# Order of the steps in the slots of an RWKV-7 layer: features between the two directions, the scan's part behind both

### Which function is being tuned?

```python
def step(S, inp):
    w_t, k_t, v_t, kk_t, kka_t = inp[:5]
    S = (S * w_t[:, :, None, :]
         - jnp.einsum('bhij,bhj->bhi', S, kk_t)[..., None] * kka_t[:, :, None, :]
         + v_t[..., None] * k_t[:, :, None, :])
    y = jnp.einsum('bhij,bhj->bhi', S, inp[5]) if emit else None
    return S, y
# for d, reverse in enumerate((False, True)): context tokens first, then the 512 tokens
# y = readout(ys[0] + ys[1], r, k_sum, v, g, ...)
```

### Which lines change?

In each slot the order of calls was: direction 0's inverse step, the scan's part, direction 1's inverse step, the features, the readout. It becomes: direction 0's inverse step, the features, direction 1's inverse step, the scan's part, the readout. No instruction is added or taken away; the same loop orders all engines.

```diff
                 for k in range(PREP_STEPS):
                     if t < groups:
                         e["prep"](t, 0, k)
+                    for what, d, i in FEATURES[t % GROUPS].get(k, ()):
+                        if t // GROUPS + 1 < PAIRS:
+                            e["feature"](t // GROUPS + 1, what, d, i)
+                    if t < groups:
+                        e["prep"](t, 1, k)
                     if t > 0 and k in SCAN_AT:
                         s, part = divmod(SCAN_AT.index(k), 3)
                         e["scan"](t - 1, s, part)
-                    if t < groups:
-                        e["prep"](t, 1, k)
-                    for what, d, i in FEATURES[t % GROUPS].get(k, ()):
-                        if t // GROUPS + 1 < PAIRS:
-                            e["feature"](t // GROUPS + 1, what, d, i)
                     if t % GROUPS == 1 and t > GROUPS and k in READOUT:
                         e["readout"](t // GROUPS - 1, READOUT[k])
```

### Where does the old version spend its time?

The page is one execution under the profiler, slowest core; times in us unless marked ns, Lnnn a source line. Parts: engine busy times, 40 slices in busy tenths (PEclk is TensorE's granted clock), DMA queues, the critical chain, the costliest instruction groups (busy, mean ns, idle before and its releaser), DMA issues.

```text
span 5255.5 us, 60380 instructions
## 1 busy us (share of the span) xinstructions
PE 4967.9 (95%) x26352; PEld 2623.9 (50%) x26352; DVE 1667.7 (32%) x3376; ACT 1005.8 (19%) x2226; POOL 81.0 (2%) x79
## 2 busy tenths in 40 slices
PE   7998999996989999988999999989999999989998
PEld 4564555553446766663444344444444444444443
DVE  3153111116135666642000211373112321472112
ACT  1052000002035555531000100042000100151000
POOL 0000000000000000000000000020000000020000
PEclk9999999998988998979999999989999999989999
DMA  5300222211100000002212121211221221211220
GB/s 218 147 22 32 80 112 80 112 48 48 44 1 2 3 2 2 3 22 116 72 72 80 67 80 66 86 65 48 80 80 72 80 80 57 95 49 64 80 76 28
DMA packets 26855, 338.46 MB, mean 64 GB/s; under 512 B 3008, under 2 KB 3008, under 8 KB 6752
## 3 DMA queue, kind: packets, MB, share of 16 engines
q1 hardware_dynamic: 23904, 324.51, 16.5%
q0 software_dynamic: 2688, 10.09, 0.5%
HBM read 330.40 MB, written 4.19 MB: 64 GB/s over the span
## 4 chain that ended last, share of the span: by engine, by line
PE 87%; DVE 6%; ACT 4%; issue 2%; DMA 0%; SPq 0%; DVEq 0%; ACTq 0%
PE ps L909 71%; PE ps L1265 1%; PE ps L1196 1%; PE ps L1237 1%; PE ps L1248 1%; PE ps L1327 1%; PE ps L955 1%; PE ps L1186 1%; PE ps L936 1%; PE ps L1314 1%; PE ps L1311 1%; ACT arena L1498 1%; DVE rstd L1854 1%; PE ps L1071 1%; PE ps L1224 1%
## 5 line engine op out<-in xcount | busy, mean ns | idle before, releaser
L909 PE MATMUL ps<-arena 128*128 128x512 f32 (+2 forms) x9600 | 3765.2, 555 | 71.9 <-DVE arena L2165 30.0
L909 PEld LDWEIGHTS ps<-arena 128*128 128x128 f32 x9600 | 1819.9, 191 | 2004.8 <-issue 1571.5
L1625 ACT ACTIVATE square<-arena 128x512 f32<-128x512 f32 x88 | 55.4, 629 | 1250.7 <-DVE arena L2137 1250.7
L2044 DVE TENSOR_TENSOR arena<-ps,arena 128x512 f32<-128x512 f32 (+1 forms) x136 | 87.6, 644 | 645.2 <-PE ps L909 645.1
L2137 DVE TENSOR_TENSOR arena<-ps,rstd 128x512 f32<-128x512 f32 x88 | 60.9, 692 | 501.5 <-PE ps L909 501.4
L2056 DVE TENSOR_TENSOR arena<-arena,ps 128x384 f32<-128x384 f32 (+1 forms) x96 | 57.5, 599 | 499.0 <-ACT arena L1547 499.0
L1547 ACT ACTIVATE arena<-ps 128x384 f32<-128x384 f32 (+1 forms) x96 | 50.5, 526 | 797.5 <-PE ps L909 797.5
L2142 DVE TENSOR_TENSOR arena<-ps,arena 128x512 f32<-128x512 f32 x88 | 60.8, 691 | 403.0 <-PE ps L909 402.9
L1265 PE MATMUL ps<-arena 64*64 64x64 f32 x3072 | 129.0, 226 | 13.0 <-ACT arena L1668 12.5
L1417 ACT ACTIVATE square<-arena 128x768 f32<-128x768 f32 (+1 forms) x64 | 48.4, 757 | 473.1 <-PE ps L936 215.6
L1686 ACT COPY arena<-ps 128x256 f32<-128x256 f32 x240 | 87.7, 372 | 258.9 <-PE ps L1237 258.7
(11 more groups left out here) (274 smaller groups left out, 3602.8 us busy)
## 6 DMA issues: line engine op xcount, KB each, us to landing
arena<-in_panels SPq DMA_DIRECT2D x145, 2048.0 KB, 7.7
arena<-in_panels SPq DMA_DIRECT2D x9, 1536.0 KB, 6.4
arena<-in_bias POOLq DMA_DIRECT2D x8, 512.0 KB, 6.5
arena<-in_x_in SPq DMA_DIRECT2D x1, 3072.0 KB, 10.8
x_save<-arena POOLq DMA_DIRECT2D x1, 2048.0 KB, 7.5
arena<-x_save POOLq DMA_DIRECT2D x1, 2048.0 KB, 28.7
out_x<-arena SPq DMA_DIRECT2D x8, 256.0 KB, 2.2
arena<-in_mem_in POOLq DMA_DIRECT2D x1, 1024.0 KB, 30.5
```

Of the source, the lines that this page charges most:

```text
L909: ins = pe.matmul(dest, left(k), right(k), start=(k == 0), stop=(k == nk - 1))
L2044: dve.tensor_tensor(Y[:, c, a:b], bank, Y[:, c, a:b], ALU.add).then_inc(sem("tile_free"), one("tile_free"))
```

### What were the times without the change?

| | |
|---|---|
| time, median of 3 runs | 5259.2 us (5256.94 to 5259.67) |
| the profiled execution's own time | 5257.28 us, span 5255.5 us |
| PE (TensorE) busy over the span | 4967.9 us, 95% |
| DVE (VectorE) busy | 1667.7 us, 32% |
| ACT (ScalarE) busy | 1005.8 us, 19% |
| mean granted clock of TensorE | 0.958 |
| first and last matmul of line 1265 (a product of the inverse) | 1550.6 and 2320.8 us |

### What was expected?

TensorE was taken to set the pace in the 770 us of slots. Two losses of 3.5 us, a gain of 3.5 us and a memset-and-mask term near nothing summed to about 3 us slower: 5262 us, range 5243 to 5279.

### Faster or slower?

New time over old: 1.006, so slower.

| | before | after |
|---|---|---|
| time, median of 4 runs | 5258.07 us (5251.42 to 5259.67) | 5288.05 us (5285.99 to 5291.31) |
| ratio after to before, 95% interval | | 1.006 (1.0043 to 1.0077) |
| span of the profiled execution | 5255.5 us | 5285.7 us |

What follows compares the result with a forecast made beforehand.

Steps and rivals of the forecast that it cites:

- A long feature was to hold up direction 1's copy: In the slots: a long feature delays direction 1's copy, not direction 0's next; cover about one slot, most waits move.
- The copies in slot 3: Slot 3: VectorE's copies get a scan part as cover, worth about a quarter of their 13.8 us, 3.5 us less.
- The stall at the exponentials: Slots 12 and 13: the 2.81 us stall splits into about 1.3 and 2.0 us, 3.5 us more over 7 pairs.
- The square root in slot 4: Slot 4: square root and table load precede direction 1's copy without scan cover; 0.5 us in 7 pairs, 3.5 us.
- The wait for VectorE's memset: Before the scan's first part: this wait, 6.2 us in all, mostly goes.
- direction 1's longer wait for its masks: Slot 1: direction 1's products wait longer for masks, offsetting the shorter memset wait; about nothing net.
- the uncertain term: After the long stall: granted clock was 0.65 for 10 us, about 3.5 us lost per pair.
- the way to a faster kernel: Split stall no longer lowers the clock, giving back 3.5 us in 7 pairs: 5238 us; chance of faster 0.24.

### Why was the prediction wrong?

The forecast was 5262 us, 5243 to 5279, with no change as the likeliest case; the measured time was 5288.05 us, 30 us slower. The main cause is the place of the features ahead of direction 1's step: with the features alone moved the kernel took 5281.4 us against 5256.5 before, and with the scan's part alone moved it took 5245.5 us, 11 us faster. Of the features, those of a pair's third group weigh most: with them put back behind both directions and the scan, and the rest of the change kept, the kernel took 5249.7 us, level with before (0.998 to 1.000).

The features' place costs time in two ways: VectorE's copies for TensorE come late, and TensorE runs longer at half its clock. By TensorE's idle time alone the two parts of the change are alike, 12.7 us more with the features alone moved and 11.3 us with the scan's part alone. They part in the busy time of the same matmuls: 12.9 us longer with the features alone moved, 25.7 us shorter with the scan's part alone.

- **A long feature was to hold up direction 1's copy instead of direction 0's next one, with a cover that "is again about one slot", so that "most of the waits move rather than end".** This step failed. VectorE copies right products only in every third slot. Behind both copies, a feature of 0.95 us in a third group had until the next right product to run, and delayed no copy. Between the two copies it delays the second at once. TensorE's cover there was direction 0's transpose (0.44 us) and the scan's part of that slot, which is short in slots 6 and 9 and absent in slot 12. TensorE stood still for 0.62, 0.68 and 0.76 us in slots 7, 10 and 13, and the waits of transposes for VectorE's copies rose from 13.8 to 35.2 us. Averaged over six pairs, counting PE's gaps by the slot of each matmul, idle time in third groups rose from 0.67 to 3.29 us, or 2.6 us in each of 7 pairs: 18 of the 25.5 us of added idle time. Both parts of the change have a share in that: with the scan's part alone moved these groups were idle for 1.52 us, with the features alone 1.78 us. The features delay the copies, and the scan's part, moved away, no longer covers the wait. Counting the cover as a sum hid that it must fall in the very slots where the copies are late.
- **The copies in slot 3 were to get a scan part as cover, 3.5 us less.** Right only in third groups, where 0.18 us of idle time went; in second groups it rose from 0.18 to 0.41 us. It gave nothing net.
- **The stall at the exponentials was to split into about 1.3 and 2.0 us, 0.5 us more per pair.** It did split, into 1.06 and 1.48 us, but with the waits in the slots beside it the sum fell, from 3.7 us a pair to 2.7. The sign of this term was wrong: the wait for the running sums that stood ahead of direction 0's transpose (0.69 us) went as well. First groups as a whole were still idle for longer, 5.05 us against 4.28, as waits came up in slots 3, 10 and 11.
- **The square root in slot 4 was to cost 0.5 us per pair.** Direction 1's left product behind it waited for 0.08 us. A wait of 0.77 us came in slot 3 instead, where the sum of squares of the keys (L1323) now comes earlier and waits for ScalarE to free its bank of PSUM, where TensorE writes its results (4.6 us in all).
- **The wait for VectorE's memset was mostly to go, and direction 1's longer wait for its masks was to take that back.** The first fell only from 6.2 to 4.6 us, and the second (L1210) grew from nothing to 4.2 us: 2.6 us slower, where nothing net was forecast.
- **The clock was named as the uncertain term, put at nothing in the sum, with a gain of 3.5 us per pair as the way to a faster kernel.** The clock moved the other way: TensorE stood at half its clock for 212.0 us of the slots, against 187.9 before. An estimate of the cost: in the kernel before, the same 16 matmuls took 0.68 us at the full clock and 1.12 us at half (granted clock 1.00 from 1906 to 1910 us, 0.50 from 1974 to 1977.5 us):

```profile
1906.07 0.68 PE L1186 MATMUL ps<-arena 64*64 64x64 f32 x16
...
1974.35 1.12 PE L1186 MATMUL ps<-arena 64*64 64x64 f32 x16
```

So about 40% of the busy time at half clock is lost, and at most 50%, if work takes twice as long. Of that time there were 201.7 us, against 174.6 before, so the clock cost some 11 to 14 us more. The matmuls of the slots nevertheless took only 4.4 us longer in sum. Behind that number stand two shifts that nearly cancel: moving the scan's part alone shortened them by 25.7 us, of which the same estimate gives 8 to 10 us to the clock and leaves the rest open, and adding the features' move to that lengthened them by 30.1 us (744.4 against 714.3 us, for the same 14156 matmuls). The first pair's first group shows a part of it: it took 42.6 us in all four kernels with its features between the directions in every slot, and 36.3 or 36.4 us in the three with them behind.

So of the 43 us between the kernel with only the scan's part moved and the changed one, 14 us are idle time and 30 us are the same matmuls, busy for longer. By the estimate 19 to 23 of these 30 us are the clock (201.7 us busy at half clock against 155.3); the rest is open. That the features' place sets both is shown, as these two kernels differ in nothing else. Why the clock falls in one group and not in the same group of the next pair was not settled: with the first groups' features put back behind both directions and the scan, and the rest of the change kept, the mean clock rose from 0.87 to 0.90 though TensorE was idle for as long as in the changed kernel (96.3 and 95.9 us).

### What carries over to other kernels?

In this kernel, where two chains take turns on TensorE, their copies out of PSUM on the same engine belong next to each other, and elementwise work that nobody waits for belongs behind the last of them, where it has until the next copy to run. It belongs behind the scan's part as well: with the features of every third slot put back behind both copies but ahead of that part, the scan's product waited 14.6 us for VectorE, and the kernel took 5274.7 us. Before such an order is changed, check cover slot by slot: a sum of covers over a period tells nothing if it is small in the slots where the long work sits. Test the parts of a reordering apart: here one part alone gained 11 us and the other alone lost 25. And compare the busy time of the same matmuls as well as the idle time: by idle time the two parts looked alike.

### What did the runs show of the hardware?

The granted clock of TensorE fell to half without any long idle time. These windows of the kernel after are a third group of 29.4 us and the 10 us behind it:

```profile
1929.60:1959.00 29.40, 26.01 (x610) 20.30 (x606) 21.53 (x54) 13.21 (x40) 0.00 (x0) 0.97 0.01 3
1959.00:1969.00 10.00, 10.00 (x130) 8.57 (x128) 2.98 (x8) 4.99 (x13) 0.00 (x0) 0.50 0.01 2
```

In the group PE was idle 3.4 us in sum, never over 0.76 us at a time, and the next 10 us ran at 1.2 GHz with PE shown busy throughout. In the kernel before, the clock fell behind the same group too, with PE idle for only 0.7 us of it, and never over 0.22 us at a time:

```profile
1906.00:1933.00 27.00, 26.33 (x618) 20.69 (x612) 21.48 (x53) 13.82 (x42) 0.00 (x0) 0.99 0.01 3
1933.00:1943.00 10.00, 10.00 (x139) 8.47 (x141) 3.14 (x9) 3.92 (x11) 0.00 (x0) 0.52 0.01 2
```

The page "TensorE: Matmul & The Clock Gate" of the Trainium skill says (What's actually happening) that the clock is set by how busy TensorE has lately been. These rows don't contradict it, but they show no long pause ahead of the fall.

A switch of ScalarE's table cost the load alone. The timeline after, slot 13 of a first group:

```profile
1995.70 0.37 ACT L1686 COPY arena<-ps 128x256 f32<-128x256 f32 x1 [2.65 <-PE ps L1237]
1996.09 1.28 ACT L1726 ACT_TABLE_LOAD   x1
...
1997.38 0.84 ACT L1726 ACTIVATE arena<-arena 128x768 f32<-128x768 f32 x1
```

The copy ended at 1996.07, the load began at 1996.09, and the exponential began 0.01 us after the load's end. The page "ScalarE: Activation LUTs" of the Trainium skill (What ACT_TABLE_LOAD costs) gives 1.28 us for the load, with which this trace agrees, and 2.66 us for a switch with its drain, with which it doesn't: here the switch took 1.31 us from the copy's end to the exponential's start, and that measurement decides.
